# A hybrid encoder trunk: weight units of 128 columns in four slots, an unrolled program, and the modulation rows made by VectorE under the dense phases

## The diff under test

The program is unrolled; `Fori` is gone. A unit is 128 columns in one of four slots of `raw` and `w_hi` (units of the token-major products `av`, `bvg`, `cv`, `co` still have 256 columns and take two slots). `w_lo` lies in the same bytes as `raw`: DVE subtracts in place, and a slot is loaded again when TensorE has filled the group of its last user. PSUM groups rotate over three bank pairs, and TensorE waits for the last reader of the very banks that it writes. The FFN has three groups of 8, 8 and 6 hidden tiles.

Modulation moves. Its first 2048 columns (shift and scale of the first norm) come in eight loads of 128 rows by 2048 columns, 1 MB each, behind x on SP's queue. TensorE multiplies them between the transposes of x, ACT and DVE copy the rows out, and 16 small transposes turn them. The other 20 blocks of 512 columns are loaded by POOL's queue in quarters (two feature tiles, 512 KB) into two buffers. DVE multiplies each feature tile by the two columns of `silu(c)` and adds up in `mod_acc`, and TensorE sums the 128 partitions with matmuls against a column of ones. The eight blocks of layer 0 stand under layer 0's projections, the twelve of layer 1 under the first two FFN groups of layer 0. Attention and gla have none.

```diff
+    FG_TILES = (8, 8, 6)
+    SLOTS = 4
+    w_lo = at("w_lo", R, [P, SLOTS * SLOT], F32R)      # R is also raw's region
+    PAIRS = 3
...
+            def sum_mods(b):                                        # TensorE, L667
+                l, c0 = MOD_BLOCKS[b]
+                for s in range(2):
+                    pe.wait_ge(acc_step[s], KD * (b + 1))
+                pe.wait_ge(mod_ready, b + 1)
+                for m in range(MOD_BLOCK // P):
+                    for s in range(2):
+                        last = mm(mod_column(l, c0 // P + m)[:, s:s + 1], mod_acc[:, b % 2, s, m * P:(m + 1) * P], ones[:, 0:1],
+                                  start=True, stop=True)
+                last.then_inc(mod_full, 1)
...
+            def modulate(m):                                        # DVE
+                b, part = MOD_ORDER[m]
+                dve.wait_ge(mod_loaded[m % 2], 16 * (m // 2 + 1))
+                for kk in range(MOD_KS):
+                    k = part * MOD_KS + kk
+                    for s in range(2):
+                        acc, c = mod_acc[:, b % 2, s, :], c_cols[:, k, s:s + 1]
+                        if k == 0:
+                            ins = v.tensor_scalar(acc, mod_raw[m % 2][:, kk, :], c, None, ALU.mult)
+                        else:
+                            ins = v.scalar_tensor_tensor(acc, mod_raw[m % 2][:, kk, :], c, acc, ALU.mult, ALU.add)
+                        ins.then_inc(acc_step[s], 1)
+            def step(u):
+                split_to(u.i - 2)
+                for m in mods_at.get(u.i, ()):
+                    modulate(m)
+                for b in done_at.get(u.i, ()):
+                    l, c0 = MOD_BLOCKS[b]
+                    complete(b + 1, l, c0 // P, (c0 + MOD_BLOCK) // P)
...
+            def mod_loads(of):                                      # POOL, m >= 2 waits for the quarter two before
+                    src = rows(w["w_mod"][l])[:, part * MOD_KS:(part + 1) * MOD_KS, c:c + MOD_BLOCK]
+                    pool.dma_start(mod_raw[m % 2][:], src).then_inc(mod_loaded[m % 2], 16)
...
                 for it in range(n):                                 # TensorE, attention
-                    modulate_units(1)
                     turn_diff(it)
...
                     differences(it)                                 # DVE, attention
-                    modulate_unit(MOD_FIRST + it)
```

More of the change, by code:

```diff
@@ L60, with __init__ @@
 DZ = 896
[L63 to L74, removed]
-def plan_units():
[L79 to L87, removed]
+class Unit:
+    def __init__(self, name, n, i, kind, slots, ks, at):
+        self.name, self.n, self.i = name, n, i
+        self.kind, self.slots, self.ks, self.at = kind, slots, ks, at
+        self.raw = at % SLOTS
@@ L114, in build @@
+    for u in units:
+        phase.setdefault(u.name, []).append(u)
     ctx = ExitStack()
@@ L427, in build @@
[L427 to L455, removed]
+        def slot_of(tile, u):
+            return tile[:, u.raw * SLOT:u.raw * SLOT + u.slots * SLOT]
@@ new lines, in build @@
+        wide = [at(f"wide{k}", H + k * 8192 if k < 3 else (W, W + 8192, A, A + 8192, A + 16384)[k - 3], [P, MOD_FIRST])
+                for k in range(KD)]
+        mods_at, sums_at, done_at = {}, {}, {}
+        host = [u for u in units if u.name in ("aq0", "lowrank0", "ak0", "av0", "bqk0", "bvg0")]
+        places = []
+        for u in host[:-2]:
+            places += [u.i] * (2 if u.kind == "token" else 1)
+        more = [u.i for l, g in ((0, 0), (0, 1)) for u in phase[f"gu{l}{g}"] + phase[f"down{l}{g}"]][1:]
@@ new lines, in run, with take_features, take, take_tokens @@
+            def run(name, take):
+                for u in phase[name]:
+                    split_to(u.i - 2)
+                    take(u)
+            def take_features(dest, scale):
+                def take(u):
+                    act.wait_ge(group_full, u.g1)
+                    for s in range(2):
+                        last = fn(seq(dest(u.n), s), pair(u.n % PAIRS)[s], ACT.Copy, scale=scale(u.n))
+                    last.then_inc(free_act, 1)
+                return take
+            def take_tokens(dest):
+                def take(u):
@@ new lines, in residual, with take @@
+            def residual(gate, l, n=None):
+                def take(u):
+                    f = u.n
+                    if n is not None and f >= 2:
+                        add_squares(n, f - 1)
+                    dve.wait_ge(group_full, u.g1)
+                    for s in range(2):
+                        last = v.scalar_tensor_tensor(seq(x[:, f, :], s), pair(f % PAIRS)[s], mod[l][:, gate + f, s:s + 1],
+                                                      seq(x[:, f, :], s), ALU.mult, ALU.add)
+                    last.then_inc(free_dve, 1)
+                    if n == 4:
+                        dve.wait_ge(free_dve, u.free[0][1])
+                        v.tensor_scalar(y[:, f, :], x[:, f, :], v_cols[:, NF + f:NF + f + 1], None, ALU.mult).then_inc(y_scaled, 1)
```

875 lines of the change are left out of this document (388 added, 487 removed).

## The program it belongs to

```python
for i in range(2):
    mod = silu(c) @ w_mod[i] + b_mod[i]            # 1024 x 6144 per layer, one row per sequence
    sh1, sc1, g1, sh2, sc2, g2 = split(mod, 6)
    h = rmsnorm(x, norm1_g[i]) * (1 + sc1) + sh1
    mix = even_mixer(h, ...) if i == 0 else odd_mixer(h, ...)
    x = x + g1 * mix
    h = rmsnorm(x, norm2_g[i]) * (1 + sc2) + sh2
    x = x + g2 * ((silu(h @ w_g) * (h @ w_u)) @ w_down)     # 2816 hidden columns
return rmsnorm(x, final_g)
```

## The kernel as it stood

| | |
|---|---|
| median of 3 runs | 2306.86 us (2302.94 to 2313.45) |
| profiled execution, span | 2301.7 us, 30054 instructions |
| PE busy | 2141.4 us, 93% |
| DVE busy | 811.4 us, 35% |
| ACT busy | 625.1 us, 27% |
| POOL busy | 40.0 us, 2% |
| read from HBM | 157.40 MB, 70 GB/s over the span |
| first dense matmul | 77.65 us after the start |
| layer 0's projections | 77.6 to 302.6 |
| attention; gla | 302.6 to 446; 446 to 613 |
| FFN of layer 0; of layer 1 | 714.6 to 1274; 1744 to 2285 |
| mLSTM | 1512 to 1640 |

### One profiled run, no edit

The page is one execution under the profiler, slowest core; times in us unless marked ns, Lnnn a source line. Parts: engine busy times, 40 slices in busy tenths (PEclk is TensorE's granted clock), DMA queues, the critical chain, the costliest instruction groups (busy, mean ns, idle before and its releaser), DMA issues.

```text
span 2301.7 us, 30054 instructions
## 1 busy us (share of the span) xinstructions
PE 2141.4 (93%) x12497; PEld 1782.9 (77%) x12497; DVE 811.4 (35%) x1449; ACT 625.1 (27%) x1016; POOL 40.0 (2%) x71
## 2 busy tenths in 40 slices
PE   5899989888898999999999889987889999999998
PEld 2788955435687888888888779965678888888887
DVE  3411157644345222222223441158634222222232
ACT  3322235551123211111211332244314221112112
POOL 1000000100000000000000000020000000000000
PEclk8899999997598999999999999998899999999999
DMA  6221135652022121222112122100022212222111
GB/s 208 76 74 56 55 130 164 201 186 71 1 64 56 55 67 39 69 72 73 49 51 74 38 66 63 56 19 1 19 55 55 73 43 63 79 62 55 56 51 67
DMA packets 226625, 161.81 MB, mean 70 GB/s; under 512 B 7596, under 2 KB 224776, under 8 KB 226536
## 3 DMA queue, kind: packets, MB, share of 16 engines
q1 hardware_dynamic: 225088, 156.46, 22.4%
q10 hardware_dynamic: 952, 3.67, 0.4%
q0 software_dynamic: 496, 0.43, 0.1%
HBM read 157.40 MB, written 3.15 MB: 70 GB/s over the span
## 4 chain that ended last, share of the span: by engine, by line
PE 83%; DVE 7%; DMA 4%; ACT 3%; issue 2%; SPq 0%; ACTq 0%; POOL 0%; DVEq 0%
PE bank L718 56%; PE bank L707 11%; PE bank L730 4%; PE bank L669 4%; DMA raw<-in_w_mod_dram 3%; PE bank L1006 1%; PE bank L936 1%; PE bank L950 1%; ACT w_hi L1123 1%; DVE w_lo L1453 1%; PE bank L944 1%; PE bank L807 1%; PE bank L979 1%; DVE weights L1809 1%; PE bank L702 1%
## 5 line engine op out<-in xcount | busy, mean ns | idle before, releaser
L718 PE MATMUL bank<-h_hi,w_hi 128*128 128x256 f32 (+1 forms) x1792 | 458.8, 338 | 10.6 <-DVE lf_row L1749 4.7
L718 PE MATMUL bank<-h_hi,w_lo 128*128 128x256 f32 (+1 forms) x1792 | 459.0, 338 | 0.0
L718 PE MATMUL bank<-h_lo,w_hi 128*128 128x256 f32 (+1 forms) x1792 | 457.4, 337 | 0.0
L1453 DVE TENSOR_TENSOR w_lo<-raw,w_hi 128x2048 fp32r<-128x2048 f32 (+2 forms) x126 | 263.6, 2092 | 426.2 <-ACT w_hi L1123 425.6
L718 PEld LDWEIGHTS bank<-h_hi,w_hi 128*128 128x128 f32 x1792 | 337.6, 189 | 51.9 <-DVE lf_row L1749 5.0
L718 PEld LDWEIGHTS bank<-h_lo,w_hi 128*128 128x128 f32 x1792 | 338.1, 189 | 38.2
L718 PEld LDWEIGHTS bank<-h_hi,w_lo 128*128 128x128 f32 x1792 | 337.8, 188 | 38.4
L1123 ACT ACTIVATE w_hi<-raw 128x2048 fp32r<-128x2048 f32 (+2 forms) x126 | 219.9, 1745 | 237.8 <-PE bank L718 161.1
L1595 DVE TENSOR_TENSOR prod<-silu_g,bank 128x256 f32<-128x256 f32 x88 | 44.8, 551 | 452.9 <-PE bank L718 450.1
L707 PE MATMUL bank<-w_hi,h_hi 128*128 128x256 f32 x672 | 190.6, 284 | 3.0 <-ACT z_e L1134 2.2
L707 PE MATMUL bank<-w_lo,h_hi 128*128 128x256 f32 x672 | 190.2, 283 | 0.0
(11 more groups left out here) (242 smaller groups left out, 2165.9 us busy)
## 6 DMA issues: line engine op xcount, KB each, us to landing
raw<-in_ffn_w_gu_dram SPq DMA_DIRECT2D x88, 512.0 KB, 4.6
raw<-in_w_mod_dram SPq DMA_DIRECT2D x80, 512.0 KB, 4.7
raw<-in_even_w_in_dram SPq DMA_DIRECT2D x24, 512.0 KB, 4.6
raw<-in_ffn_w_down_dram SPq DMA_DIRECT2D x32, 384.0 KB, 3.8
raw<-in_odd_w_in_dram SPq DMA_DIRECT2D x24, 512.0 KB, 4.6
raw<-in_ffn_w_down_dram SPq DMA_DIRECT2D x32, 320.0 KB, 3.2
late<-in_w_mod_dram SPq DMA_DIRECT2D x16, 512.0 KB, 4.7
raw<-in_even_w_out_dram SPq DMA_DIRECT2D x8, 512.0 KB, 4.5
```

Source lines behind the costliest of these rows:

```text
L718: last = mm(pair(g)[s], wk[a], seq(operand[o][:, k, :], s), start=(k == 0 and n == 0), stop=(k == K - 1 and n == 2))
L1453: v.tensor_tensor(lo, r, hi.bitcast(F32), ALU.subtract).then_inc(unit_split, 1)
```

## A guess before measuring

TensorE bounds the dense stages, hand-off chains bound attention and gates. Prologue -11, sums +44, attention -52, gates -19, split -2, phase changes -4 make -44: span 2257.7, plus 5.2 is 2263 us, range 2250 to 2278.

## Measured

Faster: a run takes 1.7% less time than it did.

The changed kernel takes 2271.3 us (median of 4 runs, 2268.91 to 2273.58) against 2306.72 before: the ratio is 0.983, interval 0.981 to 0.986, so the change saves 1.7%. Timed again, it was 0.985 (0.982 to 0.987). 2263 was forecast, and the range of the likeliest case, 2250 to 2278, held the time. Most terms have the right sign and nearly the right size; some missed, and their errors offset each other in part.

The account below looks back on a forecast made before the run.

Parts of the forecast that it names:

- the likeliest case: Whole kernel: the forecast itself, 2263 us with a range of 2250 to 2278, chance 0.46.
- the prologue: Before the first dense matmul: x first, then eight wide modulation loads, -11 us, bounds -3 and -22.
- The landing taken: Modulation quarters under dense stages: a 512 KB load from POOL's queue lands in 7 us, bounds 4.7 and 14.2.
- a quarter of the way from 88 to 113: Attention: 88 us at full clock, 113 at half; a partly lowered clock gives 94.5, so -52 us.
- rival (a): Attention runs at half clock without modulation's matmuls: it gains only 34 us, time 2281; chance 0.20.
- 16 of them are 2.0 or 3.3 us, I take 2.2: Dense stages: each of 20 modulation sums costs TensorE 2.2 us for 16 instructions, +44 us, bounds 40 and 67.
- the next combination follows: Gla gates: without modulation units the next combination directly follows the product, 13.6 us each, -19 us, bounds -12 and -22.
- The split of 2.20 us on the chain before the masks goes: Chain before the masks, after the gla gates: a 2.20 us split disappears, -2 us.
- the -4 for phase changes: Phase boundaries: waiting only for a bank pair's own last reader, and three pairs, save 4 us, bounds 0 and -8.
- Rival (b): Less on every wait: attention at DVE's rate, prologue at the loads' rate, 21 and 11 less, 2231; chance 0.14.
- (c): Dense stages: POOL's loads come late and TensorE misses weights; gain gone at 11.7 us landing, 2335 at 13; chance 0.13.
- (d): Dense stages: each sum lowers the clock, 3.3 us plus 0.8 behind, 38 more, 2301, no change; chance 0.07.

## Review

### Why the prediction was right

**Right in mechanism and size:** the prologue (-9.7 for -11), whose chain was rebuilt from rows of before; TensorE's unit as what had held the loop of attention, and not the loads alone (36 of 58 us); that VectorE's part hides under dense work as long as a quarter takes less than 5.5 us, which the run with one load ahead bore out. The landing taken (7 us, measured 4.3) was too long, but nothing hung on it.

**Right in the sum, by luck in part:** attention, -50.8 for -52. The iterations add up as forecast, 16 x 3.56 + 8 x 3.16 = 82 for 82, but those with 512 keys were faster than the terms had it (3.75) and those with 256 keys slower (2.75). The step "a quarter of the way from 88 to 113" adds 6.5 us for the clock, and nothing like them came: without its stall the stage took 89.0 us (96.4 - 7.4). The stall of 7.4 us, which the prediction does not have, fills the gap. The granted clock, 0.83 for the mLSTM's 0.87, agrees as a number and not in its making: it is no mixture within each iteration, but the lower level under the iterations with 256 keys and the full clock under those with 512. So rival (a) was true of a third of the iterations, the short ones. The Trainium skill's sentence on transposes ("TensorE: Matmul & The Clock Gate", Part 4) is neither borne out nor refuted by that clock. The Trainium skill's trap of POOL's queue ("SBUF — State Buffer", "SBUF: two separate sides") can't be told from these landings: the 12 loads that were in flight under a tensor_scalar (0.48 us each) have a median of 4.6 us and lie between 4.0 and 6.7, the others have 4.3 and, but for the first two, go up to 6.2.

**Mis-sized:** the sums. Step "16 of them are 2.0 or 3.3 us, I take 2.2" gave 44; they cost 34, with the 2.0 for the clock at the first. The row of the norm stood alone, 0.126 us per instruction, where a sum between dense matmuls takes 0.105; that the start and the end of the 12 instructions make the difference is likely and not tested. The doubled sums show that the upper bound was no idle one. (The prediction's "16 under layer 0" are 8 x 2.0; by its own 2.2 they are 17.6, as in the table above.)

**Mis-sized:** the gates, 4 x 13.6 us. The step "the next combination follows" left out TensorE's turn of the product, at half clock, and ACT's copy of it, which had been hidden behind the modulation units. 14.7 came out.

**Wrong:** "The split of 2.20 us on the chain before the masks goes". It went from there, but the step put its new place at nothing. It moved ahead of attention, where it must wait for a slot, a load and a copy, and a second one like it appeared ahead of the mLSTM. 15 us of the gain went there, and the run with those splits later brought 12 to 19 of them back. **Wrong, too:** the -4 for phase changes. The third bank pair brings nothing, and the units' alignment brought a new wait of 5 us in each layer; in sum the phase changes cost some 5 to 6 us more. Sums cheaper by 10, the attention loop better by 6, stalls dearer by 15, phase changes by 10, gates by 2 and the prologue by 1 are the 12 us between the forecast of the span and the span.

Rival (b) was too fast by what the loop's order said. (c) did not happen and (d) did at one sum of 20; both are within reach: one buffer less, or sums of twice the length, and the change is slower than before (1.013 and 1.015).

### What to carry to other kernels

Work for which an engine is idle on the average may still be the longest piece of a loop that passes the engine in order: take its place in that order, not its engine's load, as the measure, and put it where the engine is full if the loop is a chain. When a step moves, write down what its first instruction waits for at the new place: here a split of two microseconds became a stall of seven to eight, twice, because its slot, its load and its copy all began there. A resource that is shared by position (a slot's parity, a rotating bank pair) makes waits that no busy share shows; they are found in the chain as a short wait at the same phase in each layer.

### What the runs showed of the hardware

A run of sixteen one-column matmuls amid dense work left the granted clock where it was in all cases but one of the changed kernel's profile; in that one, behind an idle gap of 0.36 us, the clock was at 0.50 for 3 us, and 2.0 us were lost. Thirty-two of them brought it to the half for some 3 us behind them, which doubled the price. A wait of TensorE can cost more than its length: behind one of 4.8 us the clock was at 0.50 for nearly 5 us, and 192 matmuls took 36.26 us instead of 33.28. A mean clock hides such stretches: 0.83 in attention was 0.50 for some 20 us and then 1.00 for 52. 512 KB from POOL's queue landed in 4.3 us, no later than from SyncE's (4.7 before), but in 12.8 and 15.9 beside the prologue's loads. And a stage at half clock (0.50 in the gates of gla) gave back 0.66 us per combination at most under a raised clock, since only TensorE's turn stands on its chain.
